# Gate tables of a product-key expert layer: one 256-column product a token, with the parts added outside TensorE

**Profiler page.** The page is one execution under the profiler, slowest core; times in us unless marked ns, Lnnn a source line. Parts: engine busy times, 40 slices in busy tenths (PEclk is TensorE's granted clock), DMA queues, the critical chain, the costliest instruction groups (busy, mean ns, idle before and its releaser), DMA issues.

```text
span 2310.6 us, 35967 instructions
## 1 busy us (share of the span) xinstructions
PE 2277.3 (99%) x13406; PEld 2074.6 (90%) x13406; DVE 1665.7 (72%) x2049; ACT 1215.1 (53%) x1138; POOL 472.9 (20%) x430
## 2 busy tenths in 40 slices
PE   7999999999999999999999999999999999999997
PEld 6888888888888889999999999999999999999997
DVE  5544776665655555898899989887578778878775
ACT  5534555555454344666666556565544444444443
POOL 0001342100000000243456322222222222122100
PEclk9999999999999999999999999999999999999999
DMA  7756556545456656666676899999999999999982
GB/s 283 271 193 214 209 202 213 196 164 172 169 200 219 223 198 237 224 240 237 227 279 246 318 328 333 331 329 316 353 365 360 362 361 366 364 373 368 355 314 87
DMA packets 122285, 623.73 MB, mean 270 GB/s; under 512 B 12000, under 2 KB 40928, under 8 KB 61776
## 3 DMA queue, kind: packets, MB, share of 16 engines
q1 hardware_dynamic: 58752, 423.65, 49.6%
q0 software_dynamic: 25616, 156.65, 18.2%
q10 hardware_dynamic: 37824, 42.18, 5.1%
HBM read 576.29 MB, written 46.14 MB: 269 GB/s over the span
## 4 chain that ended last, share of the span: by engine, by line
PE 92%; DVE 4%; ACT 2%; DMA 1%; issue 1%; DVEq 0%; POOL 0%; ACTq 0%; SPq 0%; POOLq 0%
PE psum L1314 18%; PE psum L1265 17%; PE psum L957 10%; PE psum L959 10%; PE psum L958 10%; PE psum L1266 9%; PE psum L1315 8%; PE psum L1292 2%; DVE w_lo L1402 1%; PE psum L1091 1%; DMA w_raw<-in_w_units 1%; PE psum L1216 1%; PE psum L1215 1%; PE psum L1217 1%; PE psum L1052 1%
## 5 line engine op out<-in xcount | busy, mean ns | idle before, releaser
L1265 PE MATMUL psum<-h2T,w_hi 128*128 128x448 f32 x2048 | 644.6, 373 | 1.1 <-DVE w_lo L1402 0.7
L1314 PE MATMUL psum<-w_ul,w_hi 128*128 128x448 f32 x2048 | 642.7, 374 | 1.8 <-DVE w_ul L1812 1.8
L1266 PE MATMUL psum<-h2T,w_lo 128*128 128x224 f32 x2048 | 543.3, 265 | 0.0
L1315 PE MATMUL psum<-w_ul,w_lo 128*128 128x224 f32 x2048 | 541.2, 264 | 0.0
L1394 DVE TENSOR_TENSOR w_lo<-w_raw,w_hi 128x2048 fp32r<-128x2048 f32 x144 | 331.3, 2306 | 213.6 <-ACT w_hi L575 213.1
L1314 PEld LDWEIGHTS psum<-w_ul,w_hi 128*128 128x128 f32 x2048 | 384.1, 188 | 31.7 <-issue 2.6
L1265 PEld LDWEIGHTS psum<-h2T,w_hi 128*128 128x128 f32 x2048 | 383.8, 187 | 31.2 <-issue 1.2
L575 ACT ACTIVATE w_hi<-w_raw 128x2048 fp32r<-128x2048 f32 x144 | 275.5, 1913 | 253.3 <-DMA w_raw<-in_w_units 225.2
L1315 PEld LDWEIGHTS psum<-w_ul,w_lo 128*128 128x128 f32 x2048 | 390.7, 191 | 0.0
L1266 PEld LDWEIGHTS psum<-h2T,w_lo 128*128 128x128 f32 x2048 | 390.2, 191 | 0.0
L1402 DVE TENSOR_TENSOR w_lo<-raw_x,w_hi 128x2048 fp32r<-128x2048 f32 x128 | 294.2, 2301 | 76.8 <-ACT w_hi L587 74.7
(11 more groups left out here) (331 smaller groups left out, 2807.3 us busy)
## 6 DMA issues: line engine op xcount, KB each, us to landing
w_raw<-in_w_units SPq DMA_DIRECT2D x272, 1024.0 KB, 5.8
raw_x<-in_w_units SPq DMA_DIRECT2D x128, 1024.0 KB, 6.3
g_tab<-tab_scratch POOLq DMA_DIRECT2D x32, 896.0 KB, 8.0
h_in<-hid_scratch POOLq DMA_DIRECT2D x64, 448.0 KB
hid_scratch<-hst ACTq DMA_DIRECT2D x32, 448.0 KB, 5.1
tab_scratch<-gate_a ACTq DMA_DIRECT2D x14, 1024.0 KB, 7.0
proj_scratch<-evac ACTq DMA_DIRECT2D x24, 512.0 KB, 5.2
x_nat<-in_x POOLq DMA_DIRECT2D x2, 2048.0 KB, 9.2
```

The lines of the kernel that those rows point to most:

```text
L1265: pe.matmul(psum[:, k % 4, 0:2 * NU].rearrange("p (a t) -> p a t", a=2), uh, h2T[:, c, :, G:S], start=c == 0, stop=False, skip_group_check ...
L1266: ins = pe.matmul(psum[:, k % 4, NU:2 * NU], ul, h2T[:, c, 0, G:S], start=False, stop=c == KC - 1, skip_group_check=True)
L1314: pe.matmul(psum[:, c, 0:2 * NU].rearrange("p (a t) -> p a t", a=2), w_hi[:, s, o:o + P], ul, start=first, stop=False, skip_group_check=True)
L1315: return pe.matmul(psum[:, c, 0:NU], w_lo[:, s, o:o + P], ul[:, 0, :], start=False, stop=False, skip_group_check=True)
```

**Starting point.**

| quantity | value |
|---|---|
| measured time, median of 3 | 2313.14 us (2312.88 to 2314.02) |
| the profiled execution: its time, its span | 2312.33 us, 2310.6 us |
| busy share of the span: TensorE, VectorE, ScalarE, GpSimd | 99%, 72%, 53%, 20% |
| 1230 to 1330 us (tables start at 1286): TensorE, VectorE busy | 97.06, 93.93 of 100 us |
| 1330 to 1430 us (tables): TensorE, VectorE, ScalarE busy; DMA share | 100.00, 86.53, 60.48 us; 0.93 |
| 1830 to 2000 us (second layer): TensorE, VectorE busy of 170 us; DMA share | 168.96, 134.91 us; 0.92 at 355 GB/s |
| 2000 to 2280 us (second layer): TensorE, VectorE busy of 280 us; DMA share | 280.00, 214.00 us; 0.86 at 334 GB/s |
| from 1400 to 1670 us, mean of one: ScalarE copy of 896 elements from PSUM; GpSimd sum of 448 elements | 920 ns; 1479 ns |
| from 1400 to 1670 us, mean of one: comparison of 2048 elements into hot1a on VectorE; the table's copy from PSUM on ScalarE | 2292 ns; 3859 ns |
| granted TensorE clock over the span | 0.997 |

**Task.**

```python
x = x + merged @ w_out[l]                       # two token mixers before this
h2 = rmsnorm(x, norm2_g[l])
x = x + peer(h2, w_q, sub_k1, sub_k2, u_tab, v_tab)
...
def peer(xn, w_q, sub_k1, sub_k2, u_tab, v_tab):    # 256 tokens, 8 heads
    v1, i1 = lax.top_k(s1, 16)                  # scores against 128 keys, twice
    v2, i2 = lax.top_k(s2, 16)
    cand = v1[..., :, None] + v2[..., None, :]
    vals, flat = lax.top_k(cand.reshape(T, 8, 256), 16)
    e1 = take_along_axis(i1, flat // 16); e2 = take_along_axis(i2, flat % 16)
    experts = e1 * 128 + e2                     # 8 x 16 = 128 picks a token
    gates = softmax(vals)
    hid = gelu(einsum('cd,chkd->chk', x, u_tab[experts]))
    return einsum('chk,chkd->cd', gates * hid, v_tab[experts])
```

**Change tried.** Tables, and where the gathered rows go.

A token's one-hot matrices are now written by one comparison for eight tokens (`picks`). The gate is split into an upper and a lower part; ScalarE multiplies the second one-hot by the upper part, GpSimd by the lower part, and TensorE multiplies the first one-hot by the two side by side, 256 columns in the one-pass format F32R instead of 128 columns of F32. ScalarE copies the lower half of the result out of PSUM and VectorE adds the two halves into the staged table. A half block of 8 tokens follows every second unit. Of the 32 first-layer rows, 7 are handled before the tables, 18 beside them and 7 in the second layer, which now handles 39 rows instead of 32.

```diff
+TH = TB // 2
+NHALF = 2 * NTAB
-PRE = 32
-PRE_EARLY = 5
+PRE = 25
+PRE_EARLY = 7
...
-PRE_SLOTS = [(5, 3), (5, 7), (6, 3), (6, 7), (7, 3)] + [(I_TAB + (2 * n + 5) // 8, (2 * n + 5) % 8) for n in range(PRE - PRE_EARLY)]
+PRE_ROUND = {8: (3, 7), 9: (1, 3, 5), 10: (1, 5), 11: (1, 3, 5), 12: (1, 5), 13: (1, 3, 5), 14: (1, 5), 15: (1,)}
+PRE_SLOTS = [(4, 7), (5, 3), (5, 7), (6, 3), (6, 7), (7, 3), (7, 7)] + [(i, k) for i in PRE_ROUND for k in PRE_ROUND[i]]
-V_SLOTS = sorted([(0, 5)] + [(i, k) for i in range(1, U_IT - 1) for k in (1, 5)] + [(2, 7), (6, 7), (10, 7)])
+V_SLOTS = sorted([(0, 5), (0, 7)] + [(i, k) for i in range(1, U_IT - 1) for k in (1, 5)] + [(i, 3) for i in range(2, 11)])
...
+tables = psum[:, 4:8, :].rearrange("p b (t s c) -> p (b t) s c", s=2, c=PEER_NK)
...
+            def second_lower(hb):
+                pool.wait_ge(picks_done, hb + 1)
+                if hb:
+                    pool.wait_ge(tab_done, hb)
+                pool.tensor_tensor(hot2a[:, :, 1, :], picked[:, 1, :, :].bitcast(F32),
+                                   gate_lo[:, G + hb * TH:G + (hb + 1) * TH, None].to_broadcast([P, TH, PEER_NK]), ALU.mult).then_inc(hot2_done, 1)
...
             for i in range(I_TAB, I_END):
                 for j in range(4):
+                    second_lower((i - I_TAB) * 4 + j)
                     hidden_sum(i * 4 + j, j % 2)
...
-            def table_out(tb):
-                act.wait_ge(tab_done, tb + 1)
...
+            def table_slot(i, k):
+                hb = 4 * (i - I_TAB) + k // 2
+                if k % 2 == 0:
+                    if 1 <= hb <= NHALF:
+                        act.wait_ge(tab_done, hb)
+                        if hb == 1:
+                            act.wait_ge(lookup_done, ROUTES)
+                        else:
+                            act.wait_ge(tab_out, hb - 1)
+                        act.activation(low[:, :, :], tables[:, :, 1, :], ACT.Copy).then_inc(low_out, 1)
+                    if hb < NHALF:
+                        act.wait_ge(picks_done, hb + 1)
+                        if hb:
+                            act.wait_ge(tab_done, hb)
+                        for j in range(TH):
+                            t = G + hb * TH + j
+                            ins = act.activation(hot2a[:, j, 0, :], picked[:, 1, j, :].bitcast(F32), ACT.Copy, scale=gate_hi[:, t:t + 1].bitcast(F32))
+                        ins.then_inc(hot2_done, 1)
...
-                    if k % 4 == 2 and tables:
-                        table(i * 2 + (k // 4 - 2 * I_TAB))
+                    if k % 2 == 1 and tables:
+                        table(i * 4 + (k // 2 - 4 * I_TAB))
...
             def turn_picks(t):
...
-                    pe.wait_ge(tab_out, 2 * (I_PICK1 - I_TAB))
+                    pe.wait_ge(tab_out, 4 * (I_PICK1 - I_TAB))
...
-            def table(tb):
-                pe.wait_ge(hot1_done, tb + 1)
-                pe.wait_ge(hot2_done, tb + 1)
...
-                for j in range(TB):
-                    ins = pe.matmul(psum[:, 4 + j // 4, (j % 4) * P:(j % 4 + 1) * P], hot1a[:, j, :], hot2a[:, j, :], start=True, stop=True, skip_group_check=True)
+            def table(hb):
+                pe.wait_ge(picks_done, hb + 1)
+                pe.wait_ge(hot2_done, hb * 2 + 2)
...
+                for j in range(TH):
+                    ins = pe.matmul(tables[:, j, :, :], picked[:, 0, j, :], hot2a[:, j, :, :], start=True, stop=True, skip_group_check=True)
...
+            def picks(hb):
+                if hb:
+                    dve.wait_ge(hot2_done, 2 * hb)
+                    dve.wait_ge(tab_done, hb)
+                dve.tensor_tensor(picked[:, :, :, :], iota[:, None, None, :].to_broadcast([P, 2, TH, PEER_NK]),
+                                  rtT[:, 0:2, G + hb * TH:G + (hb + 1) * TH, None].to_broadcast([P, 2, TH, PEER_NK]), ALU.is_equal).then_inc(picks_done, 1)
+
+            def table_added(hb):
+                dve.wait_ge(low_out, hb + 1)
...
+                dve.tensor_tensor(staged[:, hb % 2 * TH:(hb % 2 + 1) * TH, :], tables[:, :, 0, :], low[:, :, :], ALU.add).then_inc(tab_out, 1)
...
-                        picks_hot(tb)
+                    hb = 4 * (i - I_TAB) + k // 2
+                    if k % 2 == 0 and tables and hb < NHALF:
+                        if G + hb * TH in (G, P):
+                            gates_split((G + hb * TH) // P)
+                        picks(hb)
                     lo_wide(i * 8 + (U0 + k + AHEAD), k + AHEAD)
+                    if k % 2 == 0 and tables and 1 <= hb <= NHALF:
+                        table_added(hb - 1)
```

More of the change, by code:

```diff
@@ L90, with issue_round @@
 I_ROWS, I_PICK0, I_TAB, I_PICK1, I_END = 4, 6, 8, 9, 15
-PRE_SLOTS = [(5, 3), (5, 7), (6, 3), (6, 7), (7, 3)] + [(I_TAB + (2 * n + 5) // 8, (2 * n + 5) % 8) for n in range(PRE - PRE_EARLY)]
-PRE_ISSUE = {(4, 3): 0, (5, 2): 1, (6, 0): 2, (6, 2): 3, (7, 0): 4}
+PRE_ROUND = {8: (3, 7), 9: (1, 3, 5), 10: (1, 5), 11: (1, 3, 5), 12: (1, 5), 13: (1, 3, 5), 14: (1, 5), 15: (1,)}
+PRE_SLOTS = [(4, 7), (5, 3), (5, 7), (6, 3), (6, 7), (7, 3), (7, 7)] + [(i, k) for i in PRE_ROUND for k in PRE_ROUND[i]]
+PRE_ISSUE = {(4, 2): 0, (5, 0): 1, (5, 2): 2, (6, 0): 3, (6, 2): 4, (7, 0): 5, (7, 2): 6}
+def issue_round(n):
+    if n < PRE_EARLY + 2:
+        return I_TAB, n - PRE_EARLY
+    i, k = PRE_SLOTS[n - 2]
+    return (i, (k + 1) // 2) if k < 7 else (i + 1, 0)
 PRE_BUFFER = [0 if n < PRE_EARLY else (n - PRE_EARLY + 1) % 2 for n in range(PRE)]
-V_SLOTS = sorted([(0, 5)] + [(i, k) for i in range(1, U_IT - 1) for k in (1, 5)] + [(2, 7), (6, 7), (10, 7)])
+V_SLOTS = sorted([(0, 5), (0, 7)] + [(i, k) for i in range(1, U_IT - 1) for k in (1, 5)] + [(i, 3) for i in range(2, 11)])
 VB = 4
@@ L168, in hybrid_block @@
         region(AT_MIX + 16 * KB, AT_MIX + 32 * KB, ("hst_below", [P, 4 * NU]), ("h_tmp", [P, 4, S]))
-        region(AT_NSA + 16 * KB, AT_X, ("rtT", [P, 3, S]), ("rt16", [P, 3, TB]),
+        region(AT_NSA + 16 * KB, AT_X, ("rtT", [P, 3, S]), ("hot", [P, 2, TOPK, TOPK]), ("cand", [P, TOPK, TOPK]), ("cand_cut", [P, TOPK, TOPK]),
+               ("gate_hi", [P, S], F32R), ("gate_lo", [P, S]),
                ("iota", [P, PEER_NK]), ("s_cut", [P, 2, PEER_NK]), ("v_top", [P, 2, TOPK]),
-               ("i_top", [P, 2, TOPK], U32), ("if_top", [P, 2, TOPK]), ("cand", [P, TOPK, TOPK]), ("cand_cut", [P, TOPK, TOPK]),
+               ("i_top", [P, 2, TOPK], U32), ("if_top", [P, 2, TOPK]),
                ("vals", [P, TOPK]), ("flat", [P, TOPK], U32), ("ab", [P, 2, TOPK], U32), ("abf", [P, 2, TOPK]),
-               ("ones", [P, P]), ("rs_diag", [P, NT, P]), ("hot", [P, 2, TOPK, TOPK]), ("e12", [P, 2, TOPK]), ("rexp", [P, TOPK]), ("rst", [P, 4]),
+               ("ones", [P, P]), ("rs_diag", [P, NT, P]), ("e12", [P, 2, TOPK]), ("rexp", [P, TOPK]), ("rst", [P, 4]),
                ("gsel", [P, 3, GJ]), ("gidx_f", [P, GJ]), ("gidx", [P, GJ], U32), ("dots", [P, GJ]), ("hid_g", [P, GJ]), ("wts_g", [P, GJ]), ("rs_g", [P, 1]))
-        region(AT_NSA, AT_NSA + 16 * KB, ("hot1a", [P, TB, PEER_NK]), ("hot2a", [P, TB, PEER_NK]))
+        region(AT_NSA, AT_NSA + 16 * KB, ("picked", [P, 2, TH, PEER_NK], F32R), ("hot2a", [P, TH, 2, PEER_NK], F32R))
+        region(AT_NSA + 19 * KB, AT_NSA + 23 * KB, ("low", [P, TH, PEER_NK]))
         region(AT_EVAC, AT_MIX, ("x_rep", [P, D]))
@@ L199, in hybrid_block @@
         pcT, mT_hi, mT_lo, g2, gab, qpT, keys, sc, hst = (buf["pcT"], buf["mT_hi"], buf["mT_lo"], buf["g2"], buf["gab"], buf["qpT"], buf["keys"], buf["sc"], buf["hst"])
-        hs, rs_row, rt, gate_a, rtT, rt16, iota = (buf["hs"], buf["rs_row"], buf["rt"], buf["gate_a"], buf["rtT"], buf["rt16"], buf["iota"])
+        hs, rs_row, rt, gate_a, rtT, iota = (buf["hs"], buf["rs_row"], buf["rt"], buf["gate_a"], buf["rtT"], buf["iota"])
+        picked, low, gate_hi, gate_lo = buf["picked"], buf["low"], buf["gate_hi"], buf["gate_lo"]
         s_cut, v_top, i_top, if_top, cand, cand_cut, vals, flat, ab = (buf["s_cut"], buf["v_top"], buf["i_top"], buf["if_top"], buf["cand"], buf["cand_cut"], buf["vals"], buf["flat"], buf["ab"])
-        abf, hot, e12, rexp, rst, hot1a, hot2a, h_in = (buf["abf"], buf["hot"], buf["e12"], buf["rexp"], buf["rst"], buf["hot1a"], buf["hot2a"], buf["h_in"])
+        abf, hot, e12, rexp, rst, hot2a, h_in = (buf["abf"], buf["hot"], buf["e12"], buf["rexp"], buf["rst"], buf["hot2a"], buf["h_in"])
         g_tabs, w_ul, yT, out_t, gf, sq_last = ((buf["g_tab0"], buf["g_tab1"]), buf["w_ul"], (buf["yT0"], buf["yT1"]), buf["out_t"], buf["gf"], buf["sq_last"])
@@ L216, in hybrid_block @@
         psum = ctx.enter_context(nc.psum_tensor("psum", [P, 8, NB], F32))
+        tables = psum[:, 4:8, :].rearrange("p b (t s c) -> p (b t) s c", s=2, c=PEER_NK)
+        staged = gate_a[:, :, :].rearrange("p a b -> p (a b)").rearrange("p (c t) -> p t c", t=TB)
         hid = nc.dram_tensor("hid_scratch", [PEER_NK // 4, P, 4 * NU], F32, kind="Internal").ap()
@@ L256, in hybrid_block @@
```

(95 more changed lines are left out.)

**Outcome.** Change in run time: +0.63%.

The changed kernel takes 2327.05 us (2325.87 to 2329.14) against 2313.01 us of the kernel before: 14.0 us more, a ratio of 1.0063 with a 95% interval of 1.0051 to 1.0075. It is slower. The profiled execution has a span of 2326.1 us.

The account below looks back on a forecast made before the run. TensorE was taken to bound the kernel from 1330 to 2280 us. From 2313 us, 22 us saved on fourteen table blocks and 6 us added for waits gave 2297 us, range 2290 to 2308.

Parts of the forecast that it names:

- That TensorE's stream sets the time and gets 22 us shorter: TensorE, busy throughout from 1330 to 2280 us: fourteen table blocks of 16 tokens, each 1.9 instead of 3.5 us, save 22 us.
- So steady waits should stay away: Beside the tables: VectorE at most 10.5, ScalarE about 9 of 11.0 us per half block, GpSimd's product about 3.5 us.
- The sum for VectorE: Per half block: comparison 2.3, addition about 1.3, sometimes a gathered row 2.3, two low parts 4.6; at most 10.5 us.
- The addition: VectorE's addition in each half block of the tables was put at about 1.3 us.
- That free time on VectorE keeps the waits away: Beside the tables: VectorE needs at most 10.5 of 11.0 us, less than before over a block, so no steady waits.
- The start is worse: First table block, due one unit earlier behind two more early rows, GpSimd and ScalarE: 5 to 8 us of wait.
- Turning the second half of the picks: At the start of the tables: turning these picks may cost another 1 to 2 us.
- That the second layer's transfers, with seven rows more, hold at a DMA share of 0.96: Second layer: seven more megabytes, three rows a round, raise the DMA share from 0.92 to about 0.96, which should hold.
- The rival: VectorE-ScalarE loop of about 11.5 us holds every half block, or second-layer transfers lag: 30 us back, 2320 us; slower 0.09.

**Why the prediction was wrong.**

The forecast was 2297 us, faster; the kernel took 2327.05 us, slower. The main cause: the addition that frees the PSUM banks for the next table products comes late, for two reasons that the sum had left out, and TensorE waits for it again and again (the steady waits, 15.4 us in 14 times). ScalarE is held 1.2 to 4.5 us while it issues the hidden result's store right behind the table's store of 2048 pieces, and VectorE's instructions wait for GpSimd's sums. With the table stored in 128 pieces the kernel took 2315.99 us, with GpSimd's sums cut 2316.07 us, with both 2308.61 us, below the 2313 us of the kernel before; the steady waits went from 15.4 us to 5.5, to 8.8, and to 0.5.

**That TensorE's stream sets the time and gets 22 us shorter: right.** A block of 16 tokens went from 3.49 to 1.92 us, 14 times 1.57 = 22 us.

**"So steady waits should stay away", as each engine's own work fits into the 11.0 us of a half block: wrong, and the step that turned the sign.** 15.4 us of waits came, 14 times up to 1.8 us. The sum for VectorE (at most 10.5 of 11.0 us) was mis-sized: a half block with a row took it 12.0 us, from 1452.53 to 1464.53 us, 0.2 us of it idle. More, the sums left out what one engine does to another:

- *The order of two stores on one queue.* Before, the hidden result's store was issued 12 us after the table's and took 0.34 us. The change moved the table's store into the same slot, 2 to 4 us ahead, and the second issue then held ScalarE. 13.2 of the 15.4 us of steady waits come before the products that follow such a held issue. No row of the kernel before shows this wait, but the two programs show the new place: in every four units the table's store stood in the fourth, and now stands in the second, where the hidden result's store is issued.
- *GpSimd's room.* Before, GpSimd's sum ran under the sixteen small comparisons, which have one on-chip tensor source; this is VectorE in the timeline of the kernel before:

```profile
1342.34 2.29 DVE L1754 TENSOR_TENSOR hot1a<-iota,rt 128x2048 f32<-128x2048 f32 x1
1344.55 5.17 DVE L1758 TENSOR_SCALAR hot2a<-iota,rt 128x128 f32<-128x128 f32 x16
```

and GpSimd in the same microseconds, undisturbed:

```profile
1345.33 1.16 POOL L470 TENSOR_TENSOR hs<-hs 128x448 f32<-128x448 f32 x1 [10.83 <-ACT hs L868]
1346.63 0.95 POOL L491 DMA_INDIRECT pre_ring<-in_u_rows,gidx  x1
```

  The change took these 5 us out and put a comparison with two sources in their place. Comparisons then took 2.85 us on average instead of 2.29, and row products 2.66 instead of 2.28. The Trainium skill, "SBUF — State Buffer", section "Who interferes with whom", says that a VectorE instruction with two SBUF inputs and a GpSimd instruction that reads SBUF block each other in full, whichever starts first winning. The trace agrees in both directions: 2.28 became 3.25 us on VectorE, and GpSimd's lower product, 1.90 us where nothing held it, became 3.88.
- *The addition.* Put at 1.3 us, it took 1.98 us, with its writes 64 bytes apart; written to consecutive places it took 1.21 us. That mis-sizing alone doesn't explain the waits: with the short addition the kernel was no faster (2330.81 us).

**That free time on VectorE keeps the waits away: wrong.** VectorE was over 94% busy from 1430 to 1630 us, which looks like the cause. With most of each row product left out it was 78% busy from 1430 to 1530 us and the kernel took 2328.37 us. A late addition needs no full engine: ScalarE was held as before, and the addition waited 7.7 us for the landing of the previous table's store. What the row products cost when the store holds nothing up was not run.

**"The start is worse", 5 to 8 us of wait: right in kind, a little too small.** The first block waited 9.1 us instead of 1.9, for GpSimd's lower product behind its last lookup. No run touched this, and all six experiments show it at 9.0 or 9.1 us.

**Turning the second half of the picks, 1 to 2 us: too small.** It waited 5.5 us for the addition of the block before. Behind this wait TensorE's clock was granted at 0.50 from 1338 to 1343 us, its lower level of 1.2 GHz, and that cost about 2 us more in the unit behind it (7.12 us; 5.09 us at the same place before). With the table stored in 128 pieces and the sums cut it still waited 2.9 us.

**That the second layer's transfers, with seven rows more, hold at a DMA share of 0.96: right.** The trace shows 0.96, and TensorE busy for 488.19 of 490 us there.

**The rival, a loop from comparison over scaling, upper part, low part and row back to the next comparison,** named a cycle of 11.5 us and 2320 us. The half blocks that waited started 11.8 to 13.0 us after the one before, through the terms above, but it wasn't that loop alone: with ScalarE's scaling 1.4 us shorter, 11.6 us of steady waits were left (2325.84 us).

In sum: 22 us saved; 7.2 us more at the first block, 5.5 and about 2 us at the turning, 15.4 us of steady waits given back, 30 us. The other 6 us of the 14 are small: 2.3 us stood already before the first block's wait, about 2 us came behind the tables, and the waits cost more than the idle that is listed (the 23 steps from 1345.96 to 1616.26 us are 17.8 us longer than steps of 10.98 us, with 14.8 us of idle in them). No run separated these. With the table in 128 pieces and the sums cut the kernel is still 11.6 us over the forecast; part of that is the first block's 9.1 us and the turning's 2.9 us, against 6 us put for the two, and part these small terms.

**What to carry to other kernels.**

When a product on the bounding engine is made shorter by moving work to its neighbours, don't stop at each engine's busy share: ask of every new instruction what it holds up, a queue's next issue or another engine's instruction, and what gap the removed instructions had left to others. Keep a store of many small pieces well ahead of the next store on the same queue: here 12 us were enough, and at 2 to 4 us the issuing engine was held. A high busy share of an engine is not proof: cut its load and see whether the waits go.

**What the runs showed of the hardware that was not expected.**

- In the changed kernel a store issued by ScalarE 2 to 4 us behind a store of 1 MB in 2048 pieces of 512 bytes held ScalarE for 1.2 to 4.5 us; behind the same bytes in 128 pieces, or 12 us later, it took 0.34 us.
- The issue of a gather by GpSimd took 2.84 us when it began while a VectorE instruction of 2048 elements with two on-chip sources was running, and 0.95 to 1.01 us otherwise, also beside the comparisons with one such source.
- The addition that reads PSUM and one on-chip source took 1.91 to 2.02 us with GpSimd's product beside it and 1.90 to 1.96 us without, and the product ended 1.84 us after the addition's start, so it was not held to the addition's end.
- The wait of 9.1 us was followed by table products at about half their pace: from the first of them, at 1290.71 us, to the next first-layer product passed 1.84 us where later half blocks take 0.96 us. The granted clock from 1290 to 1303 us was 0.79.
